# The last tile's result gets buffers of its own and a matching layout of the output; filler products stand between the first modulation blocks

### Which function is being tuned?

```
mod = c @ w_ada + b_ada                       # 6 vectors: sh1, sc1, gt1, sh2, sc2, gt2
h = rmsnorm(x, g_pre_mix) * (1 + sc1) + sh1
u_pool, u_x, u_b, u_c, z_a, z_b = split(h @ w_in)
y_a = windows_of_2_4_8_16(u_pool) @ w_pool * pool_scale
y_b = (u_b * conv3(u_c * u_x)) @ w_bout
merged = sigmoid(z_a) * y_a + sigmoid(z_b) * y_b
x = x + gt1 * rmsnorm(merged @ w_o, g_post_mix)
h = rmsnorm(x, g_pre_ffn) * (1 + sc2) + sh2
gate, val = split(conv3(h @ w_up))
ff = (gelu(gate) * val) @ w_down
x = x + gt2 * rmsnorm(ff, g_post_ffn)          # this is the output
```

### Which lines change?

It has two parts, which have no buffer, queue or wait in common.

1. The last tile. Four buffers `FIN`, one for each half tile n (3, 4) and each half k of the chunks, are laid out in the area `aS` behind `OF`, at byte 32768 of a partition, 2736 bytes each (4 chunks of 171 tokens). The add of L1160 writes its sum into such a buffer and no longer into `aX`. Each buffer is stored by a DMA of its own, as soon as its add is done. The place of the third tile in `yT` is now four pieces of 2736 bytes per partition, and the host puts them in order when it reads the output. The three stores of the last tile become four.
2. The start. Behind each of the modulation blocks 4 to 7 TensorE makes 22 products of 128 columns of the matrix of ones with itself, into the PSUM bank 7, which nobody reads before it is written anew. They wait for no data and nobody waits for them.

```diff
+        FIN = {(n, k): area(SA, 32768 + 2736 * (2 * (n - 3) + k), 4 * 171) for n in (3, 4) for k in range(2)}
...
+            def idle(count):
+
+                for _ in range(count):
+                    e.matmul(PS[7][:, 0:128], ONES[:, :], ONES[:, :], start=True, stop=True)
...
             for j in range(4, 8):
                 ada(j)
+                idle(22)
...
+                        y = FIN[n, k].rearrange("p (c t) -> p c t", c=4)
                         e.wait_ge(*ON.at(4, g, n, k))
-                        e.tensor_tensor(x, o, x, ALU.add).then_inc(*XR.on(4, g, n, 4 * k + 3))
+                        e.tensor_tensor(y, o, x, ALU.add).then_inc(*XR.on(4, g, n, 4 * k + 3))
...
-            half = HI[3] - LO[3]
-            e.wait_ge(*XR.at(4, 1, 3, NCH - 1))
-            e.dma_start(out=y3[:, :, 0:half], in_=x3(2, XO)[:, :, 0:half]).then_inc(*ST[2].on(1, "a", by=16))
-            for c in (0, 4):
-                e.wait_ge(*XR.at(4, 1, 4, c + 3))
-                e.dma_start(out=y3[:, c:c + 4, half:],
-                            in_=x3(2, XO)[:, c:c + 4, half:]).then_inc(*ST[2].on(*((1,) if c == 4 else (1, c)), by=16))
+            for n in (3, 4):
+                for k in range(2):
+                    lo = NCH * (TB[2] - XO) + 4 * 171 * (2 * (n - 3) + k)
+                    e.wait_ge(*XR.at(4, 1, n, 4 * k + 3))
+                    e.dma_start(out=yT[1][:, lo:lo + 4 * 171],
+                                in_=FIN[n, k][:, :]).then_inc(*ST[2].on(*((1,) if (n, k) == (4, 1) else (1, n, k)), by=16))
```

More of the change, by code:

```diff
@@ L1410, in _ @@
                 store(1, n)
-            lo, hi = TB[2] - XO, TB[3] - XO
-            y3 = yT[1][:, NCH * lo:NCH * hi].rearrange("p (c t) -> p c t", c=NCH)
-            half = HI[3] - LO[3]
-            e.wait_ge(*XR.at(4, 1, 3, NCH - 1))
-            e.dma_start(out=y3[:, :, 0:half], in_=x3(2, XO)[:, :, 0:half]).then_inc(*ST[2].on(1, "a", by=16))
-            for c in (0, 4):
-                e.wait_ge(*XR.at(4, 1, 4, c + 3))
-                e.dma_start(out=y3[:, c:c + 4, half:],
-                            in_=x3(2, XO)[:, c:c + 4, half:]).then_inc(*ST[2].on(*((1,) if c == 4 else (1, c)), by=16))
+            for n in (3, 4):
[4 more added lines that the diff above has]
+                                in_=FIN[n, k][:, :]).then_inc(*ST[2].on(*((1,) if (n, k) == (4, 1) else (1, n, k)), by=16))
             for n in range(NTILE):
@@ L1510 @@
                 lo, hi = max(TB[n], XO) - XO, TB[n + 1] - XO
-                t = y[g][:, NCH * lo:NCH * hi].reshape(128, NCH, hi - lo)
+                t = y[g][:, NCH * lo:NCH * hi]
+                if (g, n) == (1, 2):
+                    t = t.reshape(128, 2, 2, 4, 171).transpose(0, 2, 3, 1, 4)
+                t = t.reshape(128, NCH, hi - lo)
                 out[b, t0 + g * GT + lo:t0 + g * GT + hi, :] = t.transpose(2, 1, 0).reshape(hi - lo, D)
```

### What did one profiled run look like?

How to read it: one execution, slowest core, us unless ns; L and a number is a source line. 1 busy time by engine, 2 the same in 40 slices (tenths; PEclk the granted TensorE clock), 3 DMA queues, 4 the chain that set the end, 5 groups by cost and what they waited for, 6 DMA issues and landing times.

```text
span 1016.5 us, 19907 instructions; the slowest of 8 cores (1014.3 to 1016.5 us)
## 1 busy us (share of the span) xinstructions
PE 968.1 (95%) x7030; PEld 650.0 (64%) x7030; DVE 679.2 (67%) x1020; ACT 528.5 (52%) x980; POOL 90.5 (9%) x175
## 2 busy tenths in 40 slices
PE   2799999999999999999999999999999999999994
PEld 1466666666666666666666666666666666666674
DVE  3589744535755998994378774553675599899156
ACT  2462222135577888864455322213557788885222
POOL 3020211100101011001010010000010100000000
PEclk9999999999999999999999999999999999999998
DMA  9999499901864776328589749440185463331225
GB/s 197 196 169 154 65 169 171 168 11 23 120 109 60 113 113 87 56 32 152 118 155 175 240 93 168 72 84 2 21 130 99 66 111 55 57 59 30 43 52 116
DMA packets 30336, 104.45 MB, mean 103 GB/s; under 512 B 3232, under 2 KB 7456, under 8 KB 28704
## 3 DMA queue, kind: packets, MB, share of 16 engines
q0 software_dynamic: 24336, 86.06, 52.8%
q1 hardware_dynamic: 5904, 17.12, 6.1%
HBM read 176.57 MB, written 8.39 MB: 182 GB/s over the span
## 4 chain that ended last, share of the span: by engine, by line
PE 87%; DVE 4%; DMA 4%; issue 2%; ACT 2%; DVEq 0%; POOL 0%; ACTq 0%; SPq 0%; POOLq 0%
PE ps L357 74%; PE ps L425 12%; DMA ring<-w_ada 2%; DMA aS<-xT 1%; DVE aG L996 1%; PE ps L365 1%; DVE aT L951 1%; DVE aS L1063 0%; DVE aS L1052 0%; DVE aG L1043 0%; ACT aH L626 0%; DVE aH L1126 0%; ACT L602 0%; ACT L649 0%; ACT aH L745 0%
## 5 line engine op out<-in xcount | busy, mean ns | idle before, releaser
L357 PE MATMUL ps<-aH,ring 128*128 128x342 bf16 (+1 forms) x4416 | 658.6, 309 | 7.2 <-ACT aH L739 3.1
L357 PEld LDWEIGHTS ps<-aH,ring 128*128 128x128 bf16 x4416 | 427.6, 97 | 223.7 <-issue 8.6
L425 PE MATMUL ps<-aG,ring 128*128 128x342 bf16 (+2 forms) x1166 | 154.9, 294 | 0.0
L425 PEld LDWEIGHTS ps<-aG,ring 128*128 128x128 bf16 x1166 | 108.5, 97 | 45.1
L357 PE MATMUL ps<-aG,ring 128*128 128x342 bf16 x768 | 119.0, 307 | 2.8 <-ACT aS L649 1.9
L357 PEld LDWEIGHTS ps<-aG,ring 128*128 128x128 bf16 x768 | 74.0, 97 | 41.1 <-issue 4.1
L661 ACT ACTIVATE aS<-ps 128x342 f32<-128x342 f32 x156 | 62.4, 456 | 29.3 <-PE ps L357 29.1
L1258 DVE TENSOR_TENSOR aS<-ps,aS 128x342 f32<-128x342 f32 (+1 forms) x48 | 24.7, 515 | 49.8 <-PE ps L357 49.6
L649 ACT ACTIVATE aS<-ps 128x342 f32<-128x342 f32 x48 | 21.0, 458 | 68.4 <-PE ps L357 64.8
L661 ACT ACTIVATE aG<-ps 128x342 f32<-128x342 f32 x108 | 44.0, 455 | 22.5 <-PE ps L357 22.3
L807 ACT ACTIVATE aS<-ps 128x342 f32<-128x342 f32 (+1 forms) x48 | 21.9, 457 | 62.7 <-PE ps L357 62.7
(11 more groups left out here) (92 smaller groups left out, 928.7 us busy)
## 6 DMA issues: line engine op xcount, KB each, us to landing
ring<-w_in POOLq DMA_DIRECT2D x48, 512.0 KB, 18.2
ring<-w_up POOLq DMA_DIRECT2D x44, 512.0 KB, 9.6
ring<-w_ada POOLq DMA_DIRECT2D x24, 512.0 KB, 22.6
ring<-w_down POOLq DMA_DIRECT2D x32, 352.0 KB, 5.2
yT<-aX SPq DMA_DIRECT2D x3, 1368.0 KB, 10.6
ring<-w_bout POOLq DMA_DIRECT2D x8, 512.0 KB, 13.4
ring<-w_o POOLq DMA_DIRECT2D x8, 512.0 KB, 8.2
aX<-xT POOLq DMA_DIRECT2D x2, 1368.0 KB, 23.7
```

The source lines that it names most:

```text
L357: m = e.matmul(ps[:, 0:cols], l, r, start=i == 0, stop=i == len(pairs) - 1)
L425: m = e.matmul(ps[:, 0:wide(n, XO)], wd(g, c, f), gb(f, n), start=f == 0, stop=f == NFF - 1)
```

### How fast was the old version?

| | us |
|---|---|
| median of 3 runs | 1017.18 (1016.85 to 1017.84) |
| the profiled execution, its own time | 1018.03 |
| its span, slowest core (core 3) | 1016.5 |
| its span, the other cores | 1014.3 to 1016.1 |
| PE busy, core 3 | 968.1 (95%) |
| DVE busy | 679.2 (67%) |
| ACT busy | 528.5 (52%) |
| chain that ended last: PE's share | 87% |
| chain that ended last: DMA's share | 4% |

### Did it help?

Run time stayed within half a per cent, down by 0.40%.

The changed kernel takes 1013.25 us (median of 8 executions, lowest 1012.85); the kernel before, measured with it, 1017.53. The ratio is 0.9960, with a 95% interval of 0.9949 to 0.9971: 3.0 to 5.2 us faster. The forecast was 1011.4 with a range of 1009.8 to 1014.2. The direction and the range held; the likeliest case did not happen. It was the first rival, the clock that does not hold on the slowest cores, with a tail that gave more than the forecast's. "Tail" is the end of the kernel from here on, with its last stores, and a "filler" is one of the added products.

The account below looks back on a forecast made before the run. TensorE, busy 95% of the span, bounds the middle; the change touches both ends. From 1017.18 us, 3.7 for the last stores and 2.1 for an earlier 2.4 GHz clock give 1011.4, range 1009.8 to 1014.2.

Parts of the forecast that it names:

- the likeliest case: Whole kernel: tail gains 3.7 us and the start 2.1, giving 1011.4 us; chance 0.66.
- the first rival: Start: clock falls in a 2 us gap on the slowest core, only the tail pays, 1013.5 us; chance 0.17.
- Every core begins its projections at 1.2 GHz and loses 1.5 to 2.7 us: First 64 projection products: they take 11.02 to 12.22 us at the low clock, and would take 9.54 at 149 ns each.
- A filler takes 107 ns at the low level and 53 to 60 at the high one; the groups hide: Behind blocks 4 to 7: 22 fillers take 2.35 us or 1.2 to 1.3; low clock throughout delays block 7 by 0.65.
- The level holds on most cores, and on the slowest: Start: 2.4 GHz comes by the third filler group and stays through gaps of about 2 us up to the projections.
- the term of 2.1 us: Start: gain from projections at 2.4 GHz, 2.25 us on the profiled execution, left at 2.1 for other executions.
- The tail gives 3.7 us: Kernel end: with 2736-byte pieces the last store lands 4.0 us after issue instead of 7.7; bounds 3.0 to 4.45.
- The sum: Whole kernel: 3.7 us from the tail on every core and 2.1 from the start, 1017.18 - 5.8 = 1011.4.
- The range: Whole kernel: 1009.8 to 1014.2 us, from the forecast's lower bound to an unheld clock with the tail's smaller bound.
- What is late next: After an earlier start: tile 2 of x and the fourth weight of blocks 0 to 3 keep margins near 1 us.
- The rule on 512 bytes: Last stores: by the skill's rule 684-byte pieces already run at line rate, so larger rows would give nothing.

Follow-up runs that it names:

- the old layout: Tail-only kernel (own buffers, four stores, no fillers) but with the output's old layout, stores writing 684-byte pieces; against the kernel before: ratio 1.0001, 1021.4 us.
- the kernel with 512 columns: The change with fillers of 512 columns, begun ahead of the first mean squares and also behind the blocks; against the kernel before: ratio 0.9916, 1012.1 us.

### Why was the prediction right or wrong?

- *Every core begins its projections at 1.2 GHz and loses 1.5 to 2.7 us.* Right: with the clock held the 64 products take 9.69 us, against the 9.54 taken from the earlier trace rows.
- *A filler takes 107 ns at the low level and 53 to 60 at the high one; the groups hide.* Right: 2.51 and 1.39 us for 22 with the last one's tail, and block 7 is still released by its DMA on seven of the eight cores. It starts at 29.2 us as a mean, where 28.8 was the mark.
- *The level holds on most cores, and on the slowest.* This is the step that failed, and with it the term of 2.1 us. It held on two of eight (one of eight when it ran again). The working had seen that the groups become half as long at the high level and that gaps of about 2 us then open. It set against this one gap of 1.61 us behind which the clock was still high. But that gap stands alone amid full work, while core 4's gaps of 1.40 and 2.37 us stand among products of one column and groups of 1.4 us; the earlier trace rows, with a fall after 1.89 us at this very place, was the nearer row. With two of eight cores that keep the clock, or one, the slowest is one of the others, and the time is the slowest core's. With groups long enough for the gaps at the high level, the 64 products took 9.69 us on every core. The rival with this case had 0.17 and 1013.5 us; measured were 1013.25.
- *The tail gives 3.7 us.* Right in its cause, small in size: 5.2 us over the cores' last waits, 4.7 between the two slowest. Two terms were too large. The bytes of a store were put at 1.44 us, from a line through 94 ns for a packet of 684 bytes and 524 ns for one of 10,944. But the 334 GB/s behind the 524 ns are the mean of a stretch in which the engines were at work for 79.7% of the time, and the 116 GB/s behind the 94 ns are the mean of one in which they were at work all the time (the share, of modelled packet times, reads over 100%). The last column is that share:

```profile
q1 hardware_dynamic: 128, 1.24, 79.7%
...
q1 hardware_dynamic: 928, 0.62, 111.1%
```

Without the idle share a long packet takes some 420 ns, 26 bytes per ns and engine. The 2736-byte packets go at 401 GB/s, 109 ns each, or 25 bytes per ns, nearly the rate of the long ones, while the 684-byte packets take 94 ns for a quarter of the bytes. So the time of a packet does not lie on the line, and a store's bytes cost about 0.9 us. The other term is what a store costs beside its bytes, taken as 2.4 plus 0.15 for the overlap: 3.0 us less 0.9 leaves 2.1 on core 4, and on the cores whose stores land in 2.3 us about 1.4. The reading that the bytes of the old stores stop at 1014.2 is nearly so: 16 more packets follow, the last before 1014.8. The Trainium skill (DMA: Bandwidth & Descriptors, Anatomy of one DMA) has a fit, for DMAs issued from GpSimd, of 2.0 us and the bytes at 436 GB/s; that is an estimate of 2.8 us for 350 KB, and the trace, with 2.3 to 3.0 for a store from SyncE, agrees.
- *The sum.* The span of the slowest core fell by 4.6 us, from 1016.5 to 1011.9, of which its last wait is 4.7. The start gave nothing: the 64 products end at 45.14 us on core 4 (45.46 on the last core), where core 3 of before had 44.70, and 0.3 of the 0.4 are made up by 1003 us. The profiled execution by its own time fell less, from 1018.03 to 1014.32, since it is 2.4 us longer than its longest span, where before it was 1.5 and the other executions of the change have 1.5 to 1.6; what lies in that 0.9 us the spans do not show. By the kernel with the fillers alone they are worth between 0.4 us of gain and 1.3 of loss, where the forecast had 2.1 of gain. The waits of the tail gave 5.2 us as a mean and the time 4.3; the 0.9 between them lie within the interval, and their cause is not shown. That the first rival's 1013.5 came within 0.3 us of the result is luck in part: it had 3.7 us for the tail and met a smaller gain than the waits alone would give.
- *The range.* Its lower end, 1009.8, is 0.2 below the 1010.0 that the terms give; nothing hangs on it.
- *What is late next.* On core 3, with its 9.69 us, there is no wait at `ones(1, 0, 2)`: it starts at 41.90 us, to 0.1 where the prediction had it. Its lead over the kernel before is 2.65 us there and still 2.5 at 440 us. This held.
- *The rule on 512 bytes.* The last waits show it: 684-byte pieces cost 5 us more than 2736-byte ones (7.6 us with the old layout, 2.5 with the tail only). By the rule of the Trainium skill (DMA: Bandwidth & Descriptors, Specifications) both lengths are long enough for line rate; the runs do not agree with it for these stores.

What stays open is whether the fillers delay block 7's load at all. It starts 0.4 us later in the change than before, and on chip A 0.5 to 0.7 later with the fillers only than without any. But on chip A it also starts 0.2 to 0.4 later in the kernel whose only fillers stand behind it, and on chip C, with fillers from the start, it starts at 28.6 and 28.9. On chip B no kernel without fillers was profiled. The fetch of the program was tried as a cause and not borne out.

### What carries over to other kernels?

Fillers that keep a clock up must be sized for the fast clock, since they shrink when they succeed: fill the gap at the high pace, or put one group right ahead of the work that matters, where the low pace makes it long enough. With eight cores and the time of the slowest, an effect that each core has by chance counts only once nearly all cores have it. At the end of this program the size of the contiguous piece on the main memory's side set the last store's time, so lay out the output for the last store; own buffers did not help without it. A rate over a stretch is a packet's rate only if the engines are at work all through it, so read their share beside it. When a filler group is added, look for it in the trace at the place that it was meant for. The fillers from the start with the new tail have the best ratio that was measured here: 0.9916 of the kernel before, where the change has 0.9944 on the same chip.

### What did the runs show of the hardware that was not expected?

- The two levels alternate within microseconds at a light load: on core 4 of the change 2.4 GHz through three groups, 1.2 GHz from 28 us, 2.4 again at 38.
- A wait of 2.04 us in the middle of dense work was followed by a fall to the low level, 1.7 us lost (core 3 of the kernel with 512 columns), while one of 2.50 us on another core was not (core 4 of the kernel with the old layout).
- A packet of 2736 bytes took 109 ns (core 4 of the change) and one of 684 bytes 94 ns (core 3 before), in stores from on-chip to main memory.
- With 684-byte pieces the last wait has a mean over the cores of 7.3 us (before) and of 7.6 and 8.3 in two kernels on chip A; with 2736-byte pieces the means are 1.9 to 2.5 on all chips.
